# Gate and up products of an expert on the two column halves of the array

## What was changed

Before, the gate product used both column halves of the array, and the up product then did the same. Now the gate product runs on columns 0 to 63 and the up product on columns 64 to 127, side by side, each with 512 contiguous columns of its matrix per matmul. Gate comes out on partitions 0 to 63 of the bank and up on 64 to 127. One semaphore (`s_gu`) takes the place of the two for gate and up, so that the slots of both matrices are released by the last of these products. The gather of later tokens stands behind the products, and behind the transposes of expert 0 for e = 1. The tanh has 64 partitions of 512 instead of 128 of 256, in a single buffer, and waits for DVE to be done with it. DVE writes gate times (tanh + 1) to the high partitions, and the product with up by two instructions, one for each half of the hidden buffer.

```diff
--- before.py
+++ after.py
@@ -341,12 +341,12 @@
         sel_t = hx_flat.rearrange("p (t s) -> p t s", t=TT)
         slot_w = part(2 * TT * P).rearrange("p (b t n) -> p b t n", b=2, t=TT)
         hs = part(2 * 256).rearrange("p (b n) -> p b n", b=2)
-        th = part(2 * 256).rearrange("p (b n) -> p b n", b=2)
+        th = part(512)
         hT_flat = hT[:, :, :].rearrange("p c t -> p (c t)")
         xblk = hT_flat[:, 0:2 * DC * W].rearrange("p (b c s) -> p b c s", b=2, c=DC)
         yb = hT_flat[:, 2 * DC * W:2 * DC * W + 2 * 512].rearrange("p (b n) -> p b n", b=2)
         RANK, WEIGHT = 23, 13
-        router = th.rearrange("p b n -> p (b n)")
+        router = th
         wr_scaled = router[:, 0:DC * NE].rearrange("p (c e) -> p c e", c=DC)
         wr_shift = router[:, DC * NE:2 * DC * NE].rearrange("p (c e) -> p c e", c=DC)
         wr_sum = hs[:, 0, 0:NE]
@@ -520,7 +519,7 @@
                 return s_ada, it[1] + 1
             l = it[1]
             if k in ("wg", "wu", "wd"):
-                return {"wg": s_gd, "wu": s_ud, "wd": s_yd}[k], NE * l + it[2] + 1
+                return {"wg": s_gu, "wu": s_gu, "wd": s_yd}[k], NE * l + it[2] + 1
             if k == "out" and it[2] == 0:
                 return s_out0, l + 1
             g = {"z": lambda: ("Z", l, it[2], TT - 1), "gate": lambda: ("G", l, 2 * it[2] + 1),
@@ -670,7 +669,7 @@
 
                 def tokens(e, j, first_use):
                     if not first_use:
-                        pool.wait_ge(s_ud, e + (NE * l - 1))
+                        pool.wait_ge(s_gu, e + (NE * l - 1))
                     if isinstance(e, int) and e in (2, 4, 6):
                         pool.wait_ge(s_xsp, 6 * l + e)
                     first = pool.value_load(tables[l][0:1, e:e + 1] if isinstance(e, int) else tables[l][0:1, bass.ds(e, 1)],
@@ -867,9 +866,11 @@
                 xs_out(l, ps(g), 0, 0, s_xsa)
                 act.wait_ge(s_tab, l + 1)
 
-                def tanh_gate(e, j, s_done, s_tanh):
+                def tanh_gate(e, j, s_done, s_tanh, s_free=None):
                     act.wait_ge(s_done, e + 1)
-                    act.activation(th[:, j], bank[GU + j][:, 0:256], ACT.Tanh, scale=0.5).then_inc(s_tanh, 1)
+                    if s_free is not None and not (isinstance(e, int) and e == 0):
+                        act.wait_ge(s_free, e)
+                    act.activation(th[0:64, :], bank[GU + j][0:64, :], ACT.Tanh, scale=0.5).then_inc(s_tanh, 1)
 
                 def hidden_T(e, j, s_done, s_ready):
                     act.wait_ge(s_done, e + 1)
@@ -883,11 +884,9 @@
                 def step(e, j):
 
                     n = e + NE * l
-                    if isinstance(e, int) and e < 6 and e != 1:
+                    tanh_gate(n, j, s_gu, s_th, s_sw)
+                    if isinstance(e, int) and e < 6:
                         tokens_out(e)
-                    tanh_gate(n, j, s_ud, s_th)
-                    if isinstance(e, int) and e == 0:
-                        tokens_out(1)
                     hidden_T(n, j, s_hd, s_hx)
 
                 for e in range(HEAD):
@@ -1232,12 +1231,16 @@
 
             def swish(e, j, s_tanh, s_swish, s_hid):
 
+                low, high = slice(0, 64), slice(64, 128)
                 dve.wait_ge(s_tanh, e + 1)
-                dve.scalar_tensor_tensor(th[:, j], th[:, j], 1.0, bank[GU + j][:, 0:256], ALU.add, ALU.mult).then_inc(s_swish, 1)
+                dve.scalar_tensor_tensor(th[high, :], th[low, :], 1.0, bank[GU + j][low, :], ALU.add, ALU.mult).then_inc(s_swish, 1)
                 dve.wait_ge(s_swish, e + 1)
-                dve.scalar_tensor_tensor(hs[:, j].rearrange("p (v n) -> p n v", v=2), th[:, j].rearrange("p (n v) -> p n v", v=2),
-                                         0.5, bank[GU + j][:, 256:512].rearrange("p (n v) -> p n v", v=2),
-                                         ALU.mult, ALU.mult).then_inc(s_hid, 1)
+                quads = lambda a: a.rearrange("p (q m) -> p m q", m=4)
+                for half, rows in ((0, low), (1, high)):
+                    m = slice(2 * half, 2 * half + 2)
+                    ins = dve.scalar_tensor_tensor(hs[rows, j].rearrange("p (v q) -> p v q", v=2), quads(th[high, :])[:, m, :], 0.5,
+                                                   quads(bank[GU + j][high, :])[:, m, :], ALU.mult, ALU.mult)
+                ins.then_inc(s_hid, 1)
 
             def result(e, j, s_done, s_copied):
                 dve.wait_ge(s_done, e + 1)
@@ -1593,18 +1596,16 @@
                                         sel_s[:, t, part * P:(part + 1) * P], start=(t == 0), stop=(t == TT - 1))
                 return ins
 
-            def gate_up(g, wt, dst, xb, s, parts=(), value=0):
-
-                wv = wt.rearrange("p (c n u v) -> p c n u v", c=DC, u=2, v=2)
+            def gate_up(gate_w, up_w, dst, xb, s, parts=(), value=0):
+
+                wv = [w.rearrange("p (c n) -> p c n", c=DC) for w in (gate_w, up_w)]
                 for cc in range(DC):
                     if parts and cc % 4 == 0:
                         pe.wait_ge(parts[cc // 4], value)
-                    for half in range(2):
-                        ins = pe.matmul(dst[64 * half:64 * half + 64, g * 256:g * 256 + 256], xb[:, cc, :],
-                                        wv[:, cc, :, half, :],
-                                        start=(cc == 0 and g == 0), stop=(cc == DC - 1), skip_group_check=True)
-                if s is not None:
-                    ins.then_inc(s, 1)
+                    for u in range(2):
+                        ins = pe.matmul(dst[64 * u:64 * u + 64, :], xb[:, cc, :], wv[u][:, cc, :],
+                                        start=(cc == 0), stop=(cc == DC - 1), skip_group_check=True)
+                ins.then_inc(s, 1)
 
             def hidden_T(j, s):
 
@@ -1664,20 +1665,21 @@
                             xb = xblk[:, j]
                         else:
                             xb = xs[:, :, 0:W]
-                        gate_up(0, weights("wg", e, more), bank[GU + j], xb, s_gd, XC if e == 0 else (), l + 1)
-                        if e < 6:
-                            if e == 0:
-                                pe.wait_ge(s_Sl, l + 1)
-                            if e == 1:
-                                pe.wait_ge(s_xsp, 6 * l + 1)
-                            if e >= 2:
-                                pe.wait_ge(s_yc, n - 1)
-                            gather(bank[DOWN], 1 + e // 2, e % 2).then_inc(s_xsg, 1)
-                        gate_up(1, weights("wu", e, more), bank[GU + j], xb, s_ud)
+                        gate_w = weights("wg", e, more)
+                        up_w = weights("wu", e, more)
+                        gate_up(gate_w, up_w, bank[GU + j], xb, s_gu, XC if e == 0 else (), l + 1)
                     if e == 1:
                         pe.wait_ge(s_hb, n)
                         pe.wait_ge(s_swe, n)
                         hidden_T(0, s_hd)
+                    if e < 6:
+                        if e == 0:
+                            pe.wait_ge(s_Sl, l + 1)
+                        if e == 1:
+                            pe.wait_ge(s_xsp, 6 * l + 1)
+                        if e >= 2:
+                            pe.wait_ge(s_yc, n - 1)
+                        gather(bank[DOWN], 1 + e // 2, e % 2).then_inc(s_xsg, 1)
                     if e >= 2:
                         pe.wait_ge(s_yc, n - 1)
                         combine(j, s_cb, e == 2, False)
```

More of the change, by code:

```diff
@@ L430, in build @@
         s_xb = sem("expert_tokens_ready")
-        s_gd = sem("expert_gate_done")
-        s_ud = sem("expert_up_done")
+        s_gu = sem("expert_gate_up_done")
         s_yd = sem("expert_down_done")
@@ L694, in _ @@
                     f = fb[l]
-                    pool.wait_ge(s_ud, NE * (l + 1))
+                    pool.wait_ge(s_gu, NE * (l + 1))
                     with pool.Fori(0, NE) as e:
@@ L1713, in experts @@
                             pe.wait_ge(f["x"], n)
-                            gate_up(0, ring[:, 0, :], bank[GU], xblk[:, 0], None)
-                            gate_up(1, ring[:, 1, :], bank[GU], xblk[:, 0], f["up"])
+                            gate_up(ring[:, 0, :], ring[:, 1, :], bank[GU], xblk[:, 0], f["up"])
                             pe.wait_ge(f["h"], n)
```

## What the kernel has to compute

```python
D_MODEL = 1024; SEQ = 256; DEPTH = 2; N_EXPERTS = 32; TOP_K = 2
D_FF_EXPERT = D_MODEL // 2

def expert_block(args):
    xblk, e = args
    return (jax.nn.silu(xblk @ w_gate[e]) * (xblk @ w_up[e])) @ w_down[e]
...
for l in range(DEPTH):
    ...
    x = x + gt1 * hybrid_mixer(...)
    h = modulate(rms_norm(x, g_ffn[l]), sh2, sc2)
    x = x + gt2 * grouped_moe(h, w_router, w_gate[l], w_up[l], w_down[l])
```

## Baseline

| | |
|---|---|
| time, median of 3 runs | 1445.74 us (1443.99 to 1445.86) |
| the profiled execution: its own time, its span | 1445.73 us, 1443.9 us |
| TensorE (PE) busy | 1401.4 us, 97% |
| DVE, ScalarE (ACT), GpSimd (POOL) busy | 407.7, 240.9, 39.7 us |
| gate and up products of experts 1 to 31, L1603, 64 matmuls of 256 columns per expert | 3,968 matmuls, 469.2 us |
| read from HBM | 507.81 MB, 352 GB/s over the span |
| DMA by fortieths of the span, GB/s, slices 8 to 19 | 398 405 417 426 427 428 428 428 428 428 428 425 |
| DMA, slices 28 to 39 | 403 410 429 426 428 428 429 428 429 428 428 183 |

### One profiled run, no edit

One profiled execution on the slowest core, in us unless ns is written; L12 is line 12 of the kernel. 1 busy time (PEld: TensorE's weight loads), 2 busy tenths in 40 slices (PEclk: granted clock), 3 DMA queues, 4 the chain that ended last, 5 costly groups with the idle time before them and its releaser, 6 DMA issues.

```text
span 1443.9 us, 21772 instructions
## 1 busy us (share of the span) xinstructions
PE 1401.4 (97%) x9082; PEld 865.0 (60%) x9082; DVE 407.7 (28%) x1173; ACT 240.9 (17%) x516; POOL 39.7 (3%) x70
## 2 busy tenths in 40 slices
PE   5999999999999999999999999999999999999997
PEld 3546779856555555555555577896655555555554
DVE  1585532511111111111147742233111111111112
ACT  2244520121000000000023343011110000000001
POOL 0000000000000000000000000000000000000000
PEclk9999999899999999999999999999999999999999
DMA  9966886199999999999997664736999999999994
GB/s 369 389 243 266 311 344 271 66 398 405 417 426 427 428 428 428 428 428 428 425 365 291 233 229 185 286 117 241 403 410 429 426 428 428 429 428 429 428 428 183
DMA packets 62592, 509.81 MB, mean 353 GB/s; under 512 B 7872, under 2 KB 10688, under 8 KB 31808
## 3 DMA queue, kind: packets, MB, share of 16 engines
q1 hardware_dynamic: 60496, 507.83, 85.6%
q10 hardware_dynamic: 2032, 1.10, 0.2%
HBM read 507.81 MB, written 1.05 MB: 352 GB/s over the span
## 4 chain that ended last, share of the span: by engine, by line
PE 87%; DMA 6%; DVE 4%; SPq 2%; ACT 1%; issue 1%; ACTq 0%; DVEq 0%
PE bank L1603 30%; PE bank L1624 14%; PE bank L1636 8%; PE bank L1401 7%; PE bank L1474 7%; DMA extra<-in_w_up_dram 5%; PE bank L1509 4%; PE bank L1490 4%; PE bank L1592 2%; PE bank L1612 1%; SPq L578 1%; PE bank L1439 1%; PE bank L1457 1%; PE bank L1378 1%; PE bank L1428 1%; DVE ring L968 1%
## 5 line engine op out<-in xcount | busy, mean ns | idle before, releaser
L1603 PE MATMUL bank<-ring,hT 128*64 128x256 f32 x3264 | 385.5, 390 | 2.5 <-DMA ring<-in_w_up_dram 2.5
L1603 PEld LDWEIGHTS bank<-ring,hT 128*64 128x64 f32 x3264 | 223.5, 134 | 143.6 <-issue 9.8
L1236 DVE SCALAR_TENSOR_TENSOR work<-work,bank 128x256 f32<-128x256 f32 x64 | 27.0, 422 | 483.3 <-ACT work L872 483.3
L1624 PE MATMUL bank<-ring,work 128*64 128x512 f32 x672 | 153.5, 598 | 0.0
L1401 PE MATMUL bank<-ring,hT 128*128 128x512 f32 (+1 forms) x320 | 127.7, 558 | 2.5 <-ACT hT L744 2.5
L1636 PE MATMUL bank<-work,hT 64*128 64x256 f32 x1024 | 127.8, 389 | 2.0 <-DVE hT L1244 2.0
L1474 PE MATMUL bank<-hT,ring 128*128 128x256 f32 x512 | 117.3, 383 | 0.0
L1244 DVE COPY hT<-bank 128x512 f32<-128x512 f32 x64 | 44.3, 692 | 257.9 <-PE bank L1624 257.9
L1636 PEld LDWEIGHTS bank<-work,hT 64*128 64x128 f32 x1024 | 93.6, 186 | 37.1 <-issue 24.3
L1474 PEld LDWEIGHTS bank<-hT,ring 128*128 128x128 f32 x512 | 95.8, 192 | 12.6 <-issue 0.7
L1401 PEld LDWEIGHTS bank<-ring,hT 128*128 128x128 f32 x320 | 60.9, 192 | 67.4 <-issue 63.2
(11 more groups left out here) (186 smaller groups left out, 1003.8 us busy)
## 6 DMA issues: line engine op xcount, KB each, us to landing
ring<-in_w_gate_dram SPq DMA_DIRECT2D x64, 2048.0 KB, 19.7
ring<-in_w_up_dram SPq DMA_DIRECT2D x42, 2048.0 KB, 20.5
ring<-in_w_down_dram SPq DMA_DIRECT2D x42, 2048.0 KB, 22.2
ring<-in_w_ada_dram SPq DMA_DIRECT2D x24, 2048.0 KB, 12.7
extra<-in_w_up_dram SPq DMA_DIRECT2D x22, 2048.0 KB, 21.7
extra<-in_w_down_dram SPq DMA_DIRECT2D x22, 2048.0 KB, 21.1
ring<-in_w_in_dram SPq DMA_DIRECT2D x16, 2048.0 KB, 12.8
ring<-in_w_out_dram SPq DMA_DIRECT2D x4, 2048.0 KB, 13.7
```

The source lines that it names most:

```text
L1603: ins = pe.matmul(dst[64 * half:64 * half + 64, g * 256:g * 256 + 256], xb[:, cc, :], wv[:, cc, :, half, :], start=(cc == 0 and g == 0), s ...
L1624: ins = pe.matmul(bank[DOWN][64 * out_half:64 * out_half + 64, :], hx[:, j, v * P + 64 * half:v * P + 64 * half + 64], wv[:, m, :, out_hal ...
```

## Forecast, written ahead of the run

Transfers at 428 GB/s were taken to bound most of the expert stage, with a serial chain ending each layer. Added cost 2 x (3.4 + 1.7) = 10.2 us, nearly all serial, gave 1455.5 us, range 1450.5 to 1459.5.

## Timing with the edit

Run time went up by 0.53%.

The changed kernel took 1452.9 us (median of 8 runs, 1450.18 to 1454.48) where the kernel before took 1444.67 us in the same comparison (8 runs, 1442.06 to 1448.79). The ratio is 1.0053, with a 95% interval of 1.0044 to 1.0062: by the ratio 7.7 us slower, 6.4 to 9.0.

The account below looks back on a forecast made before the run.

Parts of the forecast that it names:

- this term: End of each layer: gate products wait for the up matrix too, so 7.2 us instead of 3.8 follow its last landing, +3.4 us.
- The transfers set the pace in mid stage: Most of the expert stage: DMA saturated at 428 GB/s, 14.7 us per expert, while TensorE needs 13.5 us.
- The products are shorter: Gate and up products of each expert: 32 matmuls of 512 columns take about 7.2 us, where 64 of 256 take 7.4.
- The saving is off the path: Expert stage: the 0.2 us saved per expert by shorter products does not shorten the run.
- Late slots cost 1.7 us per layer: Start of each layer's experts: gate slots held 3.4 us longer shift the transfers by 1 to 3 us, taken as 1.7.
- The longer tanh and DVE steps stay hidden: After an expert's products: the longer tanh and DVE steps stay under the combine and down products, adding no time.
- TensorE, busy nearly all the time, sets the pace, so that shorter products bring the time down to 1430 us: Rival, all 64 experts: TensorE sets the pace, 64 x 0.24 us come off, giving 1430 us; chance of faster 0.04.

## Afterwards

### Why the prediction was right, and which step was not

**Main cause.** The change makes the gate products wait for the up matrix, and the end of each layer is a serial chain behind the last up landing. In the changed kernel that chain is 3.24 us longer in layer 0 and 3.3 us in layer 1: 6.6 us of a loss of 7.7 us (6.4 to 9.0). With only that wait moved into the kernel before, it was 6.5 us slower (4.5 to 8.7), with chains longer by 3.6 and by 4.0 us. The prediction put this term at 3.4 us per layer, and it holds.

**The transfers set the pace in mid stage: right.** They moved 428 GB/s in both kernels from 400 to 700 us, while TensorE's idle time went from 1.2 us to 15.3 us. The Trainium skill's page "DMA: Bandwidth & Descriptors", section "Where 436 GB/s comes from", has about 358 GB/s as the limit from HBM for one core and 435 for the SBUF side. The 428 GB/s from HBM that this trace shows are above the first and near the second; the measurement decides.

**The products are shorter: right, but the term was too small.** The prediction took some 0.2 us per expert from the duration of the down product; the traces show 7.40 us before and 7.02 after, 0.38 us less. The columns streamed are the same; the weight loads and matmuls are half as many. The Trainium skill, page "TensorE: Matmul & The Clock Gate", section "Part 3: Packing small matmuls", has matmuls on different tiles of the array overlap, with starts some 4 ns apart. The trace agrees: the two column halves' matmuls start 0.00 to 0.01 us apart, each is recorded as some 0.59 us long, and pairs follow every 0.43 us.

**The saving is off the path: wrong for the first experts.** The prediction held that a shorter product gains nothing, as the transfers set the pace. This is the step that failed. In about the first six experts of a layer, gathers of later tokens lengthen TensorE's period (15.6 us before the change, against 14.7 us of transfers per expert). There TensorE sets when slots come free, and each 0.38 us moves the transfers. Take the issue times of the loads, each less 4.9 us for every load ahead of it; the latest value, counted from the layer's first gate product, tells when an unbroken train of transfers would have started. With the waits, releases and order of the change but the old products the train started 11.3 us after the first product, in the changed kernel 8.65 us, in the kernel before 8.05. The other way round, two more transposes per expert in the changed kernel, 0.21 us, put the train 1.3 us back.

**Late slots cost 1.7 us per layer: the mechanism is real, the size was too large.** In the kernel before, with nothing changed but that the up products release the gate slots, these came 5.8 us later, since a gather lies in between; the train started 4.4 to 4.9 us later, and the kernel was 10.7 us slower (8.8 to 12.6). With the gathers behind the products, as in the change, the train is 3.3 us behind the kernel before, and with the shorter products as well 0.6 us. In the times of the last landing the changed kernel is 0.3 us per layer behind (430.6 against 430.3 us after the first product, means of two traces and two layers), less than the 1 us by which traces differ. So 0.3 to 0.6 us per layer stand where the prediction had 1.7, and this is why it came out high. Its sum was 10.2 us (its forecast of 1455.5 us is 9.8 us above the 1445.74 us that it started from); the stages give some 7.2 us, and 7.7 us were measured.

**The longer tanh and DVE steps stay hidden: right.** After the last products of a layer they end at about 1428.9 (DVE's last two instructions start at 1427.71 and take 1.22 us), while TensorE works on combine and down until 1431.8. The timeline of ScalarE and DVE there:

```profile
1426.37 0.59 ACT L873 ACTIVATE work<-bank 64x512 f32<-64x512 f32 x1 [7.91 <-PE bank L1606]
1427.00 0.68 DVE L1236 SCALAR_TENSOR_TENSOR work<-work,bank 64x512 f32<-64x512 f32 x1 [8.38 <-ACT work L873]
1427.71 1.22 DVE L1241 SCALAR_TENSOR_TENSOR work<-work,bank 64x256 f32<-64x256 f32 x2
```

**TensorE, busy nearly all the time, sets the pace, so that shorter products bring the time down to 1430 us (the prediction's rival): out.** The change made the kernel slower. And two more transposes per expert in the changed kernel, 0.21 us for each of 64 experts, did not cost the 13 us or more that this would ask for: that kernel took 1455.35 us.

**Open.** Two kernels are about 3 us slower by their ratios than their trains of transfers and their chains behind the last landing add up to: the one that only releases the gate slots late (10.7 against 7.5), and the one with the change's order and the old products (15.8 against 12.9). Part of it is in stages that nothing changed. The time ahead of the first expert was 283.2 us in both traces of the kernel before, 284.2 and 282.5 in the changed kernel, and 285.0 with the late release; no run tells why. Whether the changed kernel's 0.3 us per layer in the transfers differs from zero is open too.

### What to carry to other kernels

Where streamed weights set the pace, a faster product gives little by itself: here 0.38 us less per expert only lengthened TensorE's waits in mid stage. Ask how much work stands behind the last landing, and do not make work on a matrix that has landed wait for one that has not. Side by side on the array means wait together and release together: price both, the wait at the end of the stream (3.24 us per layer here) and the release where the stream restarts (0.3 to 0.6 us). An engine that is off the path in mid stage can set the pace at the restart; to see it, take from each issue time the transfer time of those issued before it, and look at the latest value.

### What the runs showed of the hardware

In float32, matmuls on one column half cost 115.6 ns each at 256 columns (64 in 7.40 us) and 219 ns at 512 (32 in 7.02 us), both halves at work: 5% less for the same columns. DVE's work on the hidden values takes longer on half the partitions: 0.68 us for 64 partitions of 512, where 128 partitions of 256 took 0.42, and 1.22 us for the second step in two instructions, where one took 0.61. And behind a gap of 2.39 us in the second mixer TensorE's granted clock dips in five of the eight traces and not in the other three, with the same code: 16 matmuls behind the gap took 5.1 to 5.3 us with the dip and 3.62 without. The second mixer is 1.2 to 1.5 us longer with it, about a fifth of the effect studied here.
